# Output products of packed expert pairs in five passes a round instead of six

## The edit

In a packed round all output products are made in pieces of 32 columns, four beside each other in a pass. A pass holds the three pieces of one heavy set and one half of a light set; four such passes (sets 0, 1, 4, 5) take the halves of sets 2 and 3, and a fifth takes the halves of sets 6 and 7. The light expert's pieces thus gather in three places, one quarter of banks 4 and 5 (rows 96 to 127) and all of banks 6 and 7, and the weighted one-hot matrix of the scatter (`wpick`) has the light expert's columns in these places. Because banks 6 and 7 are filled by several groups of pieces, two products with zeros start them in each pair. Set 0's output product moves behind the fourth hidden product; set 3 is released in the pass of set 5 instead of that of set 2, and the copies of the heavy sums (VectorE) now wait for the last pass.

```diff
@@ -116,6 +116,13 @@
 
 def turns_before(p, r=0):
     return QUADS * N_FULL + 5 * (ROUNDS * (p - N_FULL) + r)
+LAST_OF = {4: ((5, False), (6, True)), 6: ((6, False), (5, True))}
+def weights_picked(p):
+    return 4 * N_FULL + 8 * (p + 1 - N_FULL) if p >= N_FULL else 4 * (p + 1)
 
 
@@ -1144,34 +1151,43 @@
                         pe.wait_ge(sems("gathered_act"), 4 * (p + 1) + 2)
                     nc.tensor.transpose(bank[3][:, 0:P], act_u[i % 3], ident[:, :]).then_inc(sems("turn_full"), 1)
 
-                def output_packed(p, r, s_):
-
-                    n = set_at(p, 2 * r, s_)
-                    pe.wait_ge(sems("turn_out"), turns_before(p, r) + LAST_PART[s_] + 1)
-                    if r == 0 and s_ == 0:
+                def output_pass(p, r, pieces, freed):
+                    for hh in range(2):
+                        for i, (s_, off, b0, row_) in enumerate(pieces):
+                            last = mm(bank[b0 + hh][row_:row_ + 32, :],
+                                      act_cols[:, COL_OF[s_] + off:COL_OF[s_] + off + 32],
+                                      slot(set_at(p, 2 * r, s_))[:, 2 * KD * P + hh * 512:2 * KD * P + (hh + 1) * 512],
+                                      start=(r == 0 and b0 == 4 and pieces[0][0] == 0),
+                                      stop=(r == ROUNDS - 1 and (pieces[0][0], row_ == 96) in LAST_OF[b0]))
+                            if hh and i in freed:
+                                release(last, set_at(p, 2 * r, s_))
+                def turned_out(p, r, i):
+                    pe.wait_ge(sems("turn_out"), turns_before(p, r) + i + 1)
+                def outputs_of(p, r, h, l, upper):
+                    turned_out(p, r, max(LAST_PART[h], LAST_PART[l]))
+                    if r == 0 and h == 0:
                         pe.wait_ge(sems("scatter_out"), 4 * p)
-                    for hh in range(2):
-                        last = mm(bank[4 + hh][0:CAP_M, :], act_cols[:, COL_OF[s_]:COL_OF[s_] + CAP_M],
-                                  slot(n)[:, 2 * KD * P + hh * 512:2 * KD * P + (hh + 1) * 512],
-                                  start=(r == 0 and s_ == 0), stop=(r == ROUNDS - 1 and s_ == 5))
-                    release(last, n)
-
-                def output_pair(p, r, s0):
-
-                    pe.wait_ge(sems("turn_out"), turns_before(p, r) + LAST_PART[s0 + 1] + 1)
-                    for hh in range(2):
-                        for i in range(2):
-                            n = set_at(p, 2 * r, s0 + i)
-                            last = mm(bank[6 + hh][i * CAP_L:(i + 1) * CAP_L, :],
-                                      act_cols[:, COL_OF[s0 + i]:COL_OF[s0 + i] + CAP_L],
-                                      slot(n)[:, 2 * KD * P + hh * 512:2 * KD * P + (hh + 1) * 512],
-                                      start=(r == 0 and s0 == 2), stop=(r == ROUNDS - 1 and s0 == 6))
-                            if hh:
-                                release(last, n)
+                        for hh in range(2):
+                            mm(bank[6 + hh][:, :], ident[:, :], iota8[:, 0:1].to_broadcast([P, 512]),
+                               start=True, stop=False)
+                    output_pass(p, r, [(h, 32 * k, 4, 32 * k) for k in range(3)]
+                                + [(l, 32, 4, 96) if upper else (l, 0, 6, 96)], (2,) if upper else (2, 3))
+                def outputs_rest(p, r):
+                    turned_out(p, r, 4)
+                    output_pass(p, r, [(6, 0, 6, 0), (6, 32, 6, 32), (7, 0, 6, 64), (7, 32, 4, 96)], (1, 3))
 
                 def spread_turns(p):
 
-                    pe.wait_ge(sems("wpick_ready"), 4 * (p + 1))
+                    pe.wait_ge(sems("wpick_ready"), weights_picked(p))
                     for u in range(2):
                         for t in range(NT):
                             last = nc.tensor.transpose(bank[2][:, (2 * u + t) * P:(2 * u + t + 1) * P],
@@ -1185,9 +1201,8 @@
                     for t in range(NT):
                         for hh in range(2):
                             for u, yg in ((0, yg_h), (1, yg_l)):
-                                rows_ = slice(0, P if u else cap_of(p))
-                                last = mm(bank[4 + 2 * t + hh][:, :], spread[rows_, u, t * P:(t + 1) * P],
-                                          yg[rows_, hh * 512:(hh + 1) * 512], start=(u == 0), stop=(u == 1))
+                                last = mm(bank[4 + 2 * t + hh][:, :], spread[:, u, t * P:(t + 1) * P],
+                                          yg[:, hh * 512:(hh + 1) * 512], start=(u == 0), stop=(u == 1))
                             last.then_inc(sems("scatter_full"), 1)
 
                 all_out()
@@ -1220,24 +1235,23 @@
                     for r in range(ROUNDS if p >= N_FULL else 0):
                         hidden_packed(p, r, 0)
                         if r:
-                            output_pair(p, r - 1, 6)
+                            outputs_rest(p, r - 1)
                         else:
                             scatter(p - 1)
                         hidden_packed(p, r, 1)
                         turn_packed(p, r, 0)
                         hidden_packed(p, r, 2)
-                        output_packed(p, r, 0)
                         turn_packed(p, r, 1)
                         hidden_packed(p, r, 3)
+                        outputs_of(p, r, 0, 2, True)
                         turn_packed(p, r, 2)
-                        output_packed(p, r, 1)
+                        outputs_of(p, r, 1, 2, False)
                         turn_packed(p, r, 3)
-                        output_pair(p, r, 2)
                         hidden_packed(p, r, 4)
                         if r == ROUNDS - 1 and p < N_HEAVY - 1:
                             gather(p + 1)
-                        output_packed(p, r, 4)
-                        output_packed(p, r, 5)
+                        outputs_of(p, r, 4, 3, True)
+                        outputs_of(p, r, 5, 3, False)
                         turn_packed(p, r, 4)
                     for q in range(QUADS if p < N_FULL else 0):
                         hidden_heavy(p, q, 0)
@@ -1256,7 +1270,7 @@
                     if p < N_FULL:
                         output_light(p, QUADS - 1)
                     else:
-                        output_pair(p, ROUNDS - 1, 6)
+                        outputs_rest(p, ROUNDS - 1)
                 scatter(N_HEAVY - 1)
 
             def forgetting():
@@ -2028,14 +2042,21 @@
 
                 def wpicks(p):
 
+                    def weights(t, c, dst, src):
+                        v.tensor_scalar(dst, src, rplace[:, t, c:c + 1], rcomb[:, t, c:c + 1], ALU.is_equal, ALU.mult
+                                        ).then_inc(sems("wpick_ready"), 1)
                     for t in range(NT):
-                        v.tensor_scalar(wpick[:, t, 0:CAP], iota_s, rplace[:, t, p:p + 1], rcomb[:, t, p:p + 1],
-                                        ALU.is_equal, ALU.mult).then_inc(sems("wpick_ready"), 1)
-                        c = slice(N_HEAVY + p, N_HEAVY + p + 1)
-                        v.tensor_scalar(wpick[:, t, CAP:2 * CAP].rearrange("p (i s) -> p i s", i=2),
-                                        iota_s[:, 0:CAP_L].unsqueeze(1).to_broadcast([P, 2, CAP_L]),
-                                        rplace[:, t, c], rcomb[:, t, c], ALU.is_equal, ALU.mult
-                                        ).then_inc(sems("wpick_ready"), 1)
+                        c, w_ = N_HEAVY + p, cap_of(p)
+                        weights(t, p, wpick[:, t, 0:w_], iota_s[:, 0:w_])
+                        if p >= N_FULL:
+                            weights(t, c, wpick[:, t, w_:CAP], iota_s[:, 32:CAP_L])
+                            weights(t, c, wpick[:, t, CAP:CAP + CAP_L], iota_s[:, 0:CAP_L])
+                        copies = slice(CAP + CAP_L if p >= N_FULL else CAP, 2 * CAP)
+                        each = 32 if p >= N_FULL else CAP_L
+                        weights(t, c, wpick[:, t, copies].rearrange("p (i s) -> p i s", i=2),
+                                iota_s[:, 0:each].unsqueeze(1).to_broadcast([P, 2, each]))
 
@@ -2154,12 +2175,11 @@
                             gathered(p + 1)
                         dve.wait_ge(sems("turn_full"), QUADS * p + q + 1)
                         v.tensor_copy(turned_l, bank[3][:, 0:P]).then_inc(sems("turn_out"), 1)
-                    n = n0 + 4 * (QUADS * p + QUADS - 1) + 1
+                    n = n0 + 4 * (QUADS * p + QUADS - 1) + (3 if p >= N_FULL else 1)
                     dve.wait_ge(sems(f"free{slot_of[n]}"), use_of[n] + 1)
                     for hh in range(2):
                         hs = slice(hh * 512, (hh + 1) * 512)
-                        c = cap_of(p)
-                        v.tensor_copy(yg_h[0:c, hs], bank[4 + hh][0:c, :]).then_inc(sems("yg_out"), 1)
+                        v.tensor_copy(yg_h[:, hs], bank[4 + hh][:, :]).then_inc(sems("yg_out"), 1)
```

## The computation

```python
def swiglu(x, w1, w3, w2):
    return (jax.nn.silu(x @ w1) * (x @ w3)) @ w2

def moe_swiglu(x, w_router, w1, w3, w2):
    ...
    for e in range(N_EXPERTS):
        out = out + combine[:, e:e + 1].astype(t.dtype) * swiglu(t, w1[e], w3[e], w2[e])
    return out.reshape(bn, s, d)
```

## The kernel as it stood

| what | value |
|---|---|
| time, median of 3 runs | 2325.69 us (2316.97 to 2328.33) |
| the profiled execution's own time | 2315.41 us |
| its span | 2313.6 us |
| TensorE (PE) busy | 2231.5 us (96%) |
| VectorE busy | 666.5 us (29%) |
| ScalarE busy | 332.8 us (14%) |
| mean DMA rate over the span | 253 GB/s |
| DMA rate from 850 to 1500 us | 401 GB/s |

### Its profile

How to read it: one execution, slowest core, us unless ns; L and a number is a source line. 1 busy time by engine, 2 the same in 40 slices (tenths; PEclk the granted TensorE clock), 3 DMA queues, 4 the chain that set the end, 5 groups by cost and what they waited for, 6 DMA issues and landing times.

```text
span 2313.6 us, 32308 instructions
## 1 busy us (share of the span) xinstructions
PE 2231.5 (96%) x13715; PEld 1461.1 (63%) x13715; DVE 666.5 (29%) x1414; ACT 332.8 (14%) x863; POOL 10.2 (0%) x36
## 2 busy tenths in 40 slices
PE   6999999999899999999999999999999999899999
PEld 5666777776666654555445455456577766667776
DVE  5762133353300011001101111235322136842222
ACT  3211000312100000000000000112211131431111
POOL 1000000000000000000000000000000000000000
PEclk8999999999899999999999999999999999799999
DMA  9744577510899979998999899922233445013430
GB/s 404 318 190 179 191 300 313 213 55 1 338 425 398 375 284 424 422 425 352 422 425 425 352 423 423 397 109 109 82 133 140 163 164 196 24 53 139 161 139 18
DMA packets 55698, 584.44 MB, mean 253 GB/s; under 512 B 6288, under 2 KB 6800, under 8 KB 8720
## 3 DMA queue, kind: packets, MB, share of 16 engines
q1 hardware_dynamic: 54576, 579.53, 61.8%
q10 hardware_dynamic: 992, 3.02, 0.4%
HBM read 581.47 MB, written 1.05 MB: 252 GB/s over the span
## 4 chain that ended last, share of the span: by engine, by line
PE 91%; DVE 6%; ACT 2%; issue 1%; DMA 1%; DVEq 0%; SPq 0%; ACTq 0%
PE bank L945 20%; PE bank L1135 16%; PE bank L959 9%; PE bank L1154 7%; PE bank L742 6%; PE bank L768 6%; PE bank L910 5%; PE bank L1071 4%; PE bank L1165 3%; PE bank L1082 2%; PE bank L1098 2%; PE bank L1115 1%; PE bank L1189 1%; PE bank L1060 1%; PE bank L1145 1%
## 5 line engine op out<-in xcount | busy, mean ns | idle before, releaser
L945 PE MATMUL bank<-h_t,ring 128*128 128x256 f32 x2112 | 466.1, 379 | 0.0
L945 PEld LDWEIGHTS bank<-h_t,ring 128*128 128x128 f32 x2112 | 401.1, 190 | 80.0 <-issue 28.7
L1135 PE MATMUL bank<-ring,scr 128*32 128x256 f32 (+1 forms) x3696 | 342.8, 380 | 0.0
L1135 PEld LDWEIGHTS bank<-ring,scr 128*32 128x32 f32 (+1 forms) x3696 | 198.6, 121 | 128.7 <-issue 36.2
L959 PE MATMUL bank<-ring,proj 128*128 128x512 f32 x528 | 239.2, 596 | 0.2
L1918 DVE SCALAR_TENSOR_TENSOR proj<-bank,cols,proj 128x254 f32<-128x254 f32 (+1 forms) x176 | 76.7, 477 | 344.7 <-ACT proj L2797 339.6
L959 PEld LDWEIGHTS bank<-ring,proj 128*128 128x128 f32 x528 | 100.7, 191 | 101.3 <-issue 96.3
L2058 DVE TENSOR_TENSOR scr<-scr,bank 128x128 f32<-128x128 f32 x105 | 30.2, 287 | 427.8 <-ACT scr L2832 427.8
L742 PE MATMUL bank<-ring,h_t 128*128 128x384 f32 (+1 forms) x448 | 139.3, 472 | 0.2 <-DVE scr L2219 0.2
L768 PE MATMUL bank<-h_t,ring 128*128 128x256 f32 x576 | 129.1, 385 | 3.0 <-DVE proj L1757 3.0
L1154 PE MATMUL bank<-ring,proj 128*96 128x512 f32 x268 | 126.1, 601 | 0.0
(11 more groups left out here) (481 smaller groups left out, 2041.4 us busy)
## 6 DMA issues: line engine op xcount, KB each, us to landing
ring<-in_stream SPq DMA_DIRECT2D x316, 1536.0 KB, 9.6
scr<-in_stream SPq DMA_DIRECT2D x25, 1536.0 KB, 11.6
proj<-in_stream SPq DMA_DIRECT2D x24, 1536.0 KB, 11.5
x<-in_x ACTq DMA_DIRECT2D x1, 1024.0 KB, 5.6
ring<-in_stream SPq DMA_DIRECT2D x1, 1024.0 KB, 30.0
gate<-in_b_ada SPq DMA_DIRECT2D x2, 512.0 KB, 20.8
out<-x SPq DMA_DIRECT2D x4, 256.0 KB, 2.1
cols<-in_cols SPq DMA_DIRECT2D x1, 1014.5 KB, 23.8
```

The lines of the kernel that those rows point to most:

```text
L945: last = mm(b[:, u * T:(u + 1) * T], w[:, u, k, :], h_t[:, k, :], start=(k == 0), stop=(k == KD - 1))
L1135: last = mm(bank[i % 3][row_:row_ + width, 0:2 * P].rearrange("p (u f) -> p u f", u=2), hg[:, k, lo:lo + width], w[s_][:, :, k, :], start= ...
```

## On the chip

Change in run time: +0.33%.

The changed kernel takes 2330.2 us (median of 20 runs, 2324.84 to 2340.47), the kernel before in the same 20 comparisons 2322.01 us (2316.32 to 2333.02). The ratio is 1.0033 with a 95% interval of 1.0019 to 1.0047: a little slower, by some 8 us.

The account below looks back on a forecast made before the run. TensorE (29.49 us a round) and the weights (29.6 us) were both taken as limits. A gain of 4.5 to 5 us a pair less 1.8 for zeroing, about 9 us for three pairs, gave 2317 us, range 2303 to 2329.

Parts of the forecast that it names:

- TensorE alone bounded the rounds before: Packed rounds: TensorE never idles, every product of the chain follows the last, and a round is 29.49 us.
- the queue was at its limit too: Packed rounds: DMA share 1.01 at 425 GB/s; eight sets of 1.573 MB need 29.6 us, as long as a round.
- a pass of four 32-wide pieces costs what a 96-wide product does: Output passes of packed rounds: 32-wide pieces should cost the same as a 96-wide product, 1.87 to 1.89 us a pass.
- TensorE's work shrinks by about 34 us: Packed rounds: five passes instead of six remove 39.3 us in 21 rounds, zeroing adds 5.3; TensorE alone would end at 2292.
- a lead of 4.5 to 5 us through each pair: Packed pairs: nine slots ahead let early rounds run at 27.6 us, gaining 4.5 to 5 us a pair before zeroing.
- two or three rounds gain 1.87 us each: Each packed pair: two to three rounds gain 1.87 us, then TensorE waits for weights at 29.6 us a round.
- the zeroing costs 1.8 us a pair: Two added zeroing products per pair: two eighths of the scatter's 7.08 us, 1.8 us a pair, 5.3 us in all.
- a shorter lead in the rounds: Set 0 held one hidden product longer, set 3 to round's end: about 9 us left where a landing takes 11.7.
- The way to a slower end that was named: Packed rounds: later, bunched releases let the queue run dry, 1 us idle in each of 21 rounds; chance of slower 0.09.
- The price of 2340 us: Whole kernel: predicted end, about 2340 us, if the queue idles 1 us in each of 21 rounds, with the zeroing.

## Review

### Why the prediction was wrong

The prediction was 2317 us, about 5 us less than the kernel before by the medians of this study, and within half a per cent; measured are 2330.2 against 2322.01 us, slower by 0.33% (interval 0.19% to 0.47%), and outside the range of 2303 to 2329.

**The main cause.** In the rounds of the packed pairs the weights came at 421 to 426 GB/s before the change, and no run here brought them faster over a round; so a TensorE that works less only waits longer. The kernel before moved eight sets in a round of 29.49 us at 425 GB/s with the DMA engines at a share of 1.01, and never waited; the changed one has 28.2 us of work in a round, takes 29.5 to 30.7 us all the same between a pair's first round and its last, and waits 22.2 us for weights in the stage (from the scatter ahead of the first packed pair to the one behind the last). The proof is the run of the changed kernel with half of each set loaded: 2306.41 us, ratio 0.9933 (0.9908 to 0.9958), no waits for weights; the kernel before with half loads stayed at 2321.99 us. The Trainium skill's page "DMA: Bandwidth & Descriptors", section Bandwidth, lists 425 GB/s for a large transfer by a single core; this case's windows agree, with 423 to 425 GB/s in the rounds that wait for weights.

**Why it is slower and not equal.** Every version with full loads moves the same 260 MB or a little less in the stage, 648 to 657 us at 394 to 401 GB/s. What differs is how long the queue stands still. It does so after each change of pairs, when all nine slots are filled and the next release is still to come. That release is the end of set 0's output pass. The change put a hidden product (3.59 us) and two products with zeros (1.92 us) ahead of it, so that from the scatter to that release 22.16 us pass instead of 16.41. In these three windows the DMA engines rest for 30.1 us instead of 21.8. With both taken out again (and one piece of set 0's pass, which needs data not ready so early, read from set 0 itself) the kernel took 2323.81 us, ratio 0.9997 (0.9983 to 1.0011), and 8.0 us less in the stage than the changed kernel, all of the 7.6 us that it had grown. Taken out alone, the zeroing was worth 4.9 us in the stage and set 0's place 2.5 us. That the rest of the queue is the link between these products and the time is argued from the windows; that the two together made the loss is shown.

**The steps, one by one.**

- That TensorE alone bounded the rounds before, that the queue was at its limit too, and that this would take most of the saving: right, and shown by the runs with half loads.
- That a pass of four 32-wide pieces costs what a 96-wide product does: right, 1.85 us against 1.89.
- That TensorE's work shrinks by about 34 us: too much. With half loads the stage is 20.9 us shorter. The passes of a round save 2.1 us by the chains (10.95 us before, 8.86 after), but a round saves only 1.3: its five turns now take 0.26 us each, where three of them took 0.11, and two of its hidden products 3.60 us instead of 3.45. In the rounds that wait for weights this made no difference.
- That the slots would carry a lead of 4.5 to 5 us through each pair, so that two or three rounds gain 1.87 us each: this is the step that failed. In each pair one round, the first, ran at TensorE's own pace of 28.3 to 28.4 us, a gain of about 1.2 us, and the zeroing in the same round (1.92 us) took more than that. From the second round on most rounds held a wait, 15 in all. That the lead was so short because the queue starts a pair behind its longer rest is likely, but no run separates it.
- That the zeroing costs 1.8 us a pair: right in size (1.92 us). But it was set against a lead that came for one round a pair only, and it was not seen that it stands ahead of the first release together with the moved hidden product. The move of set 0's pass was read as a shorter lead in the rounds, not as a longer rest of the queue at the change of pairs: from the scatter to the first release 22.16 us pass instead of 16.41, and the queue rests 8.3 us longer in the three windows.
- The way to a slower end that was named, a queue that runs dry between bunched releases in each round, is not what happened: the share stays at 0.99 to 1.01 in the rounds behind the first. Releasing set 3 late in the kernel before brought no wait and no longer stage (648.69 against 648.61 us). The price of 2340 us named for it needs the forecast lead of some 14 us for three pairs; without it the same terms (21 us of idle queue and 5.3 us of zeroing) add up to 2352.

**What stays open.** The single parts do not add up exactly, and each stage time is from one execution. With set 0's pass early and the zeroing kept, the windows behind the scatter rest 19.2 us in all, less than the 21.8 before the change, and the stage is still 5.1 us longer than before. Part of the missing rest stands ahead of the second scatter: a DMA share of 0.87 in the 30 us before it, against 1.01 in the kernel before. The late release of set 3 is a candidate: in the kernel before it moved rest ahead of the scatters too (share 0.83 and 0.84 in the 12 us before them, instead of 1.00). The run that released sets 0 and 3 early (its passes read the heavy set in place of the light one), with the zeroing kept, has a stage 3.1 us shorter than the one with set 0 alone, though their ratios, 1.0017 and 1.0020, do not differ; set 3 alone was not tried on the changed kernel. So it is shown which two things undo the loss, and the rule that the rest behind the scatter alone sets the time is not.

### What to carry to other kernels

Where the busiest engine and the DMA queue need the same time in a loop, here 29.49 and 29.6 us, expect little from an edit that shortens only the engine's work: an experiment that loads less shows what the engine's part is worth. Then ask when the queue stands still. Look for the stretch in which nothing is released, and keep the first release behind it as early as it was. A new product was dear ahead of that release and nearly free in the waits behind it: 1.92 us a pair of zeroing cost 4.9 us in three pairs, while 18 products of about 0.95 us put into the waits cost about 1 us.

### What the runs showed of the hardware

The clock fell behind waits shorter than one hidden product. In the changed kernel's packed stage it fell three times, each time just behind a wait of 1.9 to 2.2 us for weights: the hidden product there took 5.34 to 5.36 us instead of 3.60 to 3.67, and the granted clock of the first such window, which is little longer than the slow product, is 0.68:

```profile
979.80:985.20 5.40, 5.37 (x33) 3.38 (x33) 0.00 (x0) 0.00 (x0) 0.00 (x0) 0.68 1.01 428
```

That is a mixture of the two levels, 1.2 and 2.4 GHz. In the runs whose TensorE did not wait for weights (the kernel before, both kernels with half loads, the kernel before with set 3 released late) no hidden product of the packed stage was longer than 3.7 us; with waits shortened to 11.5 us in all by a product put into them, one was. The Trainium skill's page "TensorE: Matmul & The Clock Gate", section "HAM oscillation — how this bites in real kernels", tells of matmuls that run at the low clock after each wait of 3 to 5 us for a DMA; here the waits were shorter, and it was three of 15. These falls cost little, as the next wait for weights took most of them up: the three rounds that begin with one took 30.13, 29.91 and 30.74 us, those without one that end in a wait 29.50 to 30.50.
